# Intra-chunk scores of HGRN2: four 32-row matmuls and copies per block, or one of the full width

**Profiler page.** How to read it: one execution, slowest core, us unless ns; L and a number is a source line. 1 busy time by engine, 2 the same in 40 slices (tenths; PEclk the granted TensorE clock), 3 DMA queues, 4 the chain that set the end, 5 groups by cost and what they waited for, 6 DMA issues and landing times.

```text
span 1454.4 us, 23366 instructions
## 1 busy us (share of the span) xinstructions
PE 1422.4 (98%) x9464; PEld 1226.5 (84%) x9464; DVE 804.7 (55%) x1229; ACT 398.7 (27%) x637; POOL 255.8 (18%) x126
## 2 busy tenths in 40 slices
PE   7999999999999899999989999999999999999998
PEld 6898898889889788988978998897888888888886
DVE  5146667757766575776758487576460322344313
ACT  7212242232232223223222422333332211001131
POOL 2221211111111111112011201201111222113210
PEclk9999999999999999999999999999999999999999
DMA  6121111111111111111111111202213644423512
GB/s 174 44 59 30 52 44 37 47 50 37 45 52 37 36 47 44 51 30 52 37 45 38 44 52 30 66 30 73 87 59 109 210 131 152 147 91 109 203 44 101
DMA packets 134358, 102.69 MB, mean 71 GB/s; under 512 B 10096, under 2 KB 116592, under 8 KB 134256
## 3 DMA queue, kind: packets, MB, share of 16 engines
q1 hardware_dynamic: 118128, 67.67, 15.5%
q10 hardware_dynamic: 16128, 33.56, 6.7%
HBM read 80.24 MB, written 20.97 MB: 70 GB/s over the span
## 4 chain that ended last, share of the span: by engine, by line
PE 89%; DVE 5%; ACT 2%; issue 2%; POOL 0%; ACTq 0%; DVEq 0%; POOLq 0%
PE banks L1046 54%; PE banks L1055 13%; PE banks L1248 6%; PE banks L1100 4%; PE banks L1080 3%; PE banks L1090 2%; DVE kappa L748 1%; DVE q_hi L731 1%; PE banks L1163 1%; PE banks L1139 1%; PE banks L1165 1%; PE banks L1158 1%; PE banks L1145 1%; PE banks L1110 1%; PE banks L1109 1%
## 5 line engine op out<-in xcount | busy, mean ns | idle before, releaser
L394 POOL TENSOR_TENSOR w_lo<-w_raw,w_hi 128x1024 fp32r<-128x1024 f32 x95 | 230.7, 2428 | 1098.4 <-ACT w_hi L439 1098.4
L1046 PE MATMUL banks<-hT_hi,w_hi 128*128 128x512 f32 x1024 | 409.9, 400 | 10.7 <-issue 7.6
L1046 PE MATMUL banks<-hT_hi,w_lo 128*128 128x512 f32 x1024 | 401.4, 392 | 0.0
L1046 PE MATMUL banks<-hT_lo,w_hi 128*128 128x512 f32 x1024 | 401.0, 392 | 0.0
L1046 PEld LDWEIGHTS banks<-hT_hi,w_hi 128*128 128x128 f32 x1024 | 193.4, 189 | 46.6 <-issue 4.0
L1046 PEld LDWEIGHTS banks<-hT_lo,w_hi 128*128 128x128 f32 x1024 | 193.6, 189 | 42.5 <-issue 4.9
L1046 PEld LDWEIGHTS banks<-hT_hi,w_lo 128*128 128x128 f32 x1024 | 193.4, 189 | 41.9
L1055 PE MATMUL banks<-w_hi,hT_hi 128*128 128x256 f32 x512 | 147.2, 288 | 0.0
L1055 PE MATMUL banks<-w_lo,hT_hi 128*128 128x256 f32 x512 | 144.9, 283 | 0.0
L1055 PE MATMUL banks<-w_hi,hT_lo 128*128 128x256 f32 x512 | 144.9, 283 | 0.0
L439 ACT ACTIVATE w_hi<-w_raw 128x1024 fp32r<-128x1024 f32 x96 | 101.4, 1056 | 135.7 <-issue 66.3
(11 more groups left out here) (167 smaller groups left out, 2109.6 us busy)
## 6 DMA issues: line engine op xcount, KB each, us to landing
w_raw<-in_w_in SPq DMA_DIRECT2D x80, 512.0 KB, 3.7
gate_d<-gate_out ACTq DMA_DIRECT2D x32, 256.0 KB, 2.0
gate_in<-gate_d ACTq DMA_DIRECT2D x32, 256.0 KB, 2.7
x_tok<-in_x SPq DMA_DIRECT2D x8, 512.0 KB, 6.7
osb_d<-qT ACTq DMA_DIRECT2D x16, 256.0 KB, 2.0
ohg_d<-hq ACTq DMA_DIRECT2D x16, 256.0 KB, 2.0
osb_raw<-osb_d ACTq DMA_DIRECT2D x8, 512.0 KB, 5.4
w_raw<-in_w_sb_proj SPq DMA_DIRECT2D x8, 512.0 KB, 3.7
```

Source lines behind the costliest of these rows:

```text
L394: nc.gpsimd.tensor_tensor(w_lo[:, slot, :, :], w_raw[:, parity, :, :], w_hi[:, slot, :, :].bitcast(F32), ALU.subtract).then_inc(w_ready, 1)
L1046: last = mm(pj[b], w[:, slot, k, :], halfs(t[:, k, :], b), start=k == 0 and z == 0, stop=k == KT - 1 and z == 2)
```

**Old kernel.**

| | before |
|---|---|
| median of 3 runs (lowest to highest) | 1455.91 us (1455.79 to 1456.18) |
| profiled execution, its time / its span | 1456.18 us / 1454.4 us |
| TensorE matmul (PE), busy | 1422.4 us, 98%, 9464 instructions |
| TensorE weight load (PEld), busy | 1226.5 us, 84% |
| VectorE (DVE), busy | 804.7 us, 55%, 1229 instructions |
| ScalarE (ACT), busy | 398.7 us, 27% |
| GpSimd (POOL), busy | 255.8 us, 18% |
| chain that ended last, by engine | PE 89%; DVE 5%; ACT 2%; issue 2% |
| granted TensorE clock | 0.996 of full speed |

**Reference program.**

```python
cum = jnp.cumsum(gc, axis=2)
rel = cum[:, :, :, None, :] - cum[:, :, None, :, :]
decay = jnp.exp(jnp.where(causal, rel, -jnp.inf))
scores = jnp.einsum('bhtk,bhtsk,bhsk->bhts', qc, decay, kc)
o = (jnp.einsum('bhts,bhsv->bhtv', scores, vc)
     + jnp.einsum('bhtk,bhkv->bhtv', qc * jnp.exp(cum), state))
```

**Patch.** For sizes 4, 8 and 16, one matmul for each tile takes the first `128 - size` keys as weights against all 64 odd queries, where four of 32 keys against 16 queries did; it computes the entries between different groups of 32 tokens too. One predicated copy over `128 - size` rows with the whole mask takes the wanted entries, where four copies of 32 rows did. Twenty blank lines at the top of the file are left out of the diff.

```diff
@@ -866,13 +886,10 @@
 
                         dve.wait_ge(const_made, CONSTANTS)
                         dve.wait_ge(hs_taken, TAKEN * a + u + 3)
-                        for first in range(0, P, 32):
-                            rows = slice(first, first + 32)
-                            last = v.copy_predicated(chunks[rows, :, rows].rearrange("p n (i two b) -> p n i two b", two=2, b=size)[:, :, :, 1, :],
-                                                     level_mask[rows, u - 1, first // 2:first // 2 + 16].bitcast(I32).rearrange("p (i b) -> p i b", b=size)
-                                                     .unsqueeze(1).broadcast_to([32, NT, 16 // size, size]),
-                                                     half[rows, 0:NT * 16].rearrange("p (n i b) -> p n i b", n=NT, b=size))
-                        last.then_inc(hs_taken, 1)
+                        v.copy_predicated(chunks[0:P - size].rearrange("p n (i two b) -> p n i two b", two=2, b=size)[:, :, :, 1, :],
+                                          level_mask[0:P - size, u - 1, :].bitcast(I32).rearrange("p (i b) -> p i b", b=size)
+                                          .unsqueeze(1).broadcast_to([P - size, NT, P // 2 // size, size]),
+                                          half[0:P - size].rearrange("p (n i b) -> p n i b", n=NT, b=size)).then_inc(hs_taken, 1)
                     multiply_totals(a, u, even, odd)
                 if u == 9:
 
@@ -1140,10 +1157,9 @@
                                           start=True, stop=True)
                         else:
 
-                            for first in range(0, P, 32):
-                                odd = tile(hq[s], n)[:, first:first + 32].rearrange("p (i two b) -> p i two b", two=2, b=size)[:, :, 1, :]
-                                last = mm(half[first:first + 32, n * 16:(n + 1) * 16].rearrange("p (i b) -> p i b", b=size),
-                                          tile(hk[s], n)[:, first:first + 32], odd, start=True, stop=True)
+                            odd = tile(hq[s], n).rearrange("p (i two b) -> p i two b", two=2, b=size)[:, :, 1, :]
+                            last = mm(half[0:P - size, n * 64:(n + 1) * 64].rearrange("p (i b) -> p i b", b=size),
+                                      tile(hk[s], n)[:, 0:P - size], odd, start=True, stop=True)
                     last.then_inc(hs_done, 1)
                 if u == 8:
                     pe.wait_ge(decayed, 8 * a + 8)
```

**Estimate beforehand.** The prediction took TensorE, busy 98% of the span, to bound the kernel. It added 24 levels x 0.98 us = 23.5 us to 1455.9 us and nothing for the rest, giving 1479.4 us; range 1468 to 1486 us.

**After the run.** Run time went up by 0.66%.

The changed kernel takes 1465.2 us (median; 1464.85 to 1466.89) where the kernel before takes 1455.85 us: ratio 1.0066, 95% interval 1.0051 to 1.0081.

A forecast was written before the change was run, and what follows sets the result against it.

The forecast's parts named there:

- priced a record of the new form by its weight columns: Changed TensorE levels: at 0.84 ns a weight column, 103 ns a record, 1.65 us for a level of 16.
- The prediction's 67 ns: TensorE records of 64 weight columns against 64 moving ones: 1.08 us for 16 records, 67 ns each.
- that term: The 24 changed levels on TensorE's critical path: 0.98 us more each, 23.5 us in all.
- added nothing and took nothing: VectorE's copies and TensorE's rare waits for them, 3.6 us in all: no change to the forecast time.
- TensorE's longer work gives VectorE more room: TensorE's waits for VectorE's copies, 3.6 us in all: longer matmul work leaves VectorE more time; counted as nothing.
- Copy, mis-sized but without weight: VectorE: four copies of 0.295 us become one of almost 128x512, 1.33 us, about 0.15 us longer each.
- The rival to the forecast: Changed levels: loads hide, 67 ns a record, 9.8 us more; vanishing waits return it to 1456 us; chance of same 0.03.

The follow-up runs named there:

- shifted new kernel: The changed kernel with eight small matmuls (32 TensorE instructions) added in front of its first transpose: 1475.18 us, ratio 1.0131 against the kernel before.
- shifted old kernel: The kernel before with eight small matmuls (32 TensorE instructions) added in front of its first transpose: 1449.4 us against 1456.19 us, ratio 0.9952.

**Why the prediction was right in direction and too high in size.**

**Main cause of the slowdown: wide weight loads, one behind the other.** The changed levels run on TensorE, which bounds the kernel, and each costs 1.59 us (mean) instead of 0.67, together 22.05 us more. The prediction had priced a record of the new form by its weight columns, 103 ns, against 67 ns by moving columns. The trace bears it out at three sizes with the moving side fixed at 64 columns: records of 124, 120 and 112 weight columns take 1.653 / 16 = 103 ns, 1.604 / 16 = 100 ns and 1.503 / 16 = 94 ns, 0.83 to 0.84 ns a weight column. The kernel before has a fourth size: its records of 64 weight columns against 64 moving ones start every 58 ns inside a level, those of 124 every 108 ns, and (108 - 58) / 60 is again 0.83 ns. (The prediction's 67 ns includes the 107 ns behind that level's first record.) With the matmuls widened alone and the four copies kept, the kernel took 1465.0 us, the same as with both, so the copies have no part in the slowdown. The Trainium skill, "TensorE: Matmul & The Clock Gate", section "LDWEIGHTS (loading the stationary operand)", gives a load as its columns divided by 1.2, in ns, whatever the rows; the wide loads of this case agree, at 0.83 to 0.84 ns a column, and no run here varies the rows.

The number of weight columns hardly changed, though: 64 x 32 = 2048 for an old level, 16 x 124 = 1984 or fewer for a new one. What changed is the pace. The four old matmuls of a tile write to four different groups of 32 PSUM partitions, and the records of such a level start in groups of four, 7, 6, 7 and 12 ns apart, so 32 to 34 ns for 128 weight columns; those of size 32, in two such positions, start in pairs every 32 ns. So the old form seems to have been cheap because its narrow matmuls ran side by side, which the wide form gives up. This is read from the spacing of starts; no run changed the width or the number of positions alone.

**What failed: counting nothing beside that term.** The prediction took the 24 levels, added 23.5 us, and then wrote that it added nothing and took nothing for the rest. The term itself was 1.45 us too large (it had worked out 104, 101 and 94 ns for the three sizes and took 103 for all). Three things beside it gave time back.

1. *Instruction blocks behind the loop's back jump, 9.1 us.* This is the larger part of the miss. TensorE handles heads 2 to 7 in a loop of three rounds, so it jumps back twice. The old kernel paid for a stop there that the prediction had not looked for: behind both back jumps TensorE ran three matmuls and stopped 2.39 us (first jump) while its next block of instructions was fetched. The clock fell to half (1.2 GHz) during that stop, and two projection slots took 10.8 and 9.5 us instead of 5.6. The change leaves out 288 instructions ahead of the loop, a block of 256 and 32 more; the block's end now lies some 42 instructions behind the jump's target instead of 10, no stop follows, and both slots take 5.58 us. That this is position and not the shorter stream was shown in both directions by eight tiny matmuls (32 instructions) at the program's start, where TensorE idles anyway: the old kernel went from 1456.2 to 1449.4 us, the new one from 1465.2 to 1475.2 us. The Trainium skill, "Runtime: NRT & Kernel Launch", section "Instruction fetch mechanics", says that instructions are refilled in 16 KiB blocks of 256, the next one fetched while the current one runs, and that a taken branch to a target outside the window stalls. The traces agree with the 256 and with a pause at each jump (1.4 to 1.9 us), and they show a second pause where the target's own block ends too soon.
2. *The wait ahead of the 32-column matmuls, 2.7 us.* Before, TensorE waited there for VectorE. The prediction said that TensorE's longer work gives VectorE more room, and then took nothing for it. VectorE's chain starts from the scores that TensorE writes ahead of the changed level, so 0.8 us more behind those scores covers the 0.3 us that it lacked in each head. With four copies and wide matmuls the wait was gone; with one copy and the old matmuls 2.1 us of it went as well. The two halves don't add.
3. *The hand-over into the short matmuls, 2.25 us.* Each old level cost more than its 0.67 us: the run ahead of it was 0.094 us longer. In the records, the first load of 32 columns starts 0.20 us after the last full-width matmul starts, and the first load of the wide form 3 ns after it. Why the 32-column load starts late wasn't tested.

**Copy, mis-sized but without weight.** The prediction took 1.33 us for the new copy from a copy of 128x512 that moves every second element. It takes 0.71 us, less than the chain of four that it replaces (1.20 to 1.24 us).

**The rival to the forecast.** It said that loads hide and records pace at 67 ns, +9.8 us, and that vanishing waits then bring the kernel back to 1456 us. The measured +9.3 us is near the first number by accident: the records pace at 94 to 103 ns.

Without the accident of position the change costs about 17 to 19 us: 22.05 - 2.25 = 19.8 us for the levels with their entrance, less 2.7 us of waits, is 17.1 us by the spacing of the records, and the new kernel with the block's end put back measured 19.0 us more than the old one. That kernel's 1475.2 us lies inside the predicted range of 1468 to 1486 us, so the block's end alone moved the result out of it. Of the other 1.9 us, 0.5 are the two loop slots (20.7 us in the shifted new kernel, 20.2 in the old); the rest lies in neither and stays unexplained, as does 1.1 us of the 9.1 by which the spans of the old and the new kernel differ. Also open is why the clock fell at one jump of the shifted old kernel after a pause of 1.86 us and not at the other after 1.92 us.

**What to carry to other kernels.**

On an engine that bounds the kernel, price a wide matmul record by the larger of two estimates from rows of this case: 0.84 ns for each weight column, and 0.45 ns for each moving column (24 projection matmuls of 512 moving columns in 5.51 us). Narrow matmuls in several positions are cheaper than that, 10.4 ns a record here where 32 columns would give 27, so merging four of them into one wide matmul leaves fewer records and more time where the wide weights meet few moving columns. Before forecasting an edit of unrolled code ahead of a loop on that engine, look at the chain just behind each back jump: an "issue" stop after a few records, with a lower clock behind it, is a cost that any change of the instruction count ahead can remove or bring. To judge the edit itself, compare at equal position, with a few cheap instructions as filler.

**What the runs showed of the hardware.**

- Eight tiny matmuls at the start moved one kernel by -6.8 us and the other by +10 us; a block is 256 instructions.
- A stop of about 2 us on TensorE can cost more than its length: behind it 21 projection matmuls took 7.59 us instead of 4.8, most of them at half clock.
- Sixty-four matmul records of 32 weight columns and 16 moving columns, spread over four output positions, take 0.67 us, 10.4 ns each, less than 32 columns at the 0.84 ns a column of the wide loads (27 ns). Inside a level four such records start in 32 to 34 ns, and of the records of size 32, in two positions, two in 32 ns.
- Predicated copies of 512 elements in each partition took 1.33 us where the target is every second element, and 0.71 us where it comes in blocks of 4, 8 or 16. One of 256 elements in pairs took 0.73 us. No run separates the target's pattern from that of the mask and the source.
